# GpSimd takes the add after the gated projection and v's scale; norms, seeds and weight sums change places

## What was changed

- ple: VectorE's product gate * projection goes to SBUF, and GpSimd adds it to h. GpSimd casts the next stage's first weights between these adds. The projection's bank is free after the product.
- sg: GpSimd multiplies the normalised v (now f32) by its scale before the mixing matmul, so that the step after it is one add per half (2 instructions of 512 columns for 8 of 128).
- Order: the next mixer's second-tile norm is applied inside the mixer, after the work that its first tile needs; conv begins with other groups; the statistics of norms come one step later in mix and fin; the reciprocal root is read from PSUM for most norms; p's loads come after the second set of ffn_w_down; DOWN_LAST, the T sums and the act sums of the first quad change places; the load of Ln's table is asked for elsewhere.
- x's second tile is loaded after two weight pieces instead of four.

```diff
-SLAG = 2
+SLAG = {"mix": 3, "ffn": 2, "fin": 3}
-DOWN_LAST = ("P1", "P2", "P8", "P9", "P5", "P6", "P7", "P3")
-APPLY_AT = {3: (0, 1), 4: (2, 3), 5: (4, 5), 6: (6, 7)}
+DOWN_LAST = ("P1", "P8", "P2", "P9", "P5", "P6", "P7", "P3")
+APPLY_AT = {"ffn": {3: (0, 1), 4: (2, 3), 5: (4, 5), 6: (6, 7)},
+            "mix": {4: (0, 1), 5: (2, 3), 6: (4, 5), 7: (6, 7)}}
+PLE_APPLY_AT = {4: (0, 1), 5: (2, 3, 4), 6: (5, 6, 7)}
...
-                if q == 0:
+                if q == 1:
                     pv = pT[L].rearrange("(kc p) t -> p kc t", p=128)
...
+        def rstd_in_sbuf(norm, t):
+            return t == 1 and (norm[0] == "ffn" or norm[0] == "mix" and norm[2] % 2 == 1)
... conv on TensorE
+                if L == 0:
+                    part("C", 0, 0)
+                    part("C", 1, 0)
+                    for kc in range(KC):
+                        norm_stat(("mix", b, 0), 1, kc)
+                    for name in "XB":
+                        part(name, 0, 0)
+                        part(name, 1, 0)
+                else:
+                    part("C", 0, 0)
+                    part("X", 0, 0)
+                    norm_rest(("mix", b, L))
+                    part("B", 0, 0)
+                    for name in "CXB":
+                        part(name, 1, 0)
... sg on VectorE
+                    for half in range(2):
+                        v.tensor_tensor(
+                            out=act[:, 4 * half:4 * half + 4, csl],
+                            in0=ps[:, 6 + half, :].rearrange("p (a b) -> p a b", a=4),
+                            in1=Rt[:, half * 512:(half + 1) * 512].rearrange("p (a b) -> p a b", a=4),
+                            op=ALU.add).then_inc(*at.inc("act", "mix", b, L, tc, half))
                 for tc in range(NCH):
                     stats_of(tc)
+                    if tc == 0:
+                        apply(norm, 1, range(4), h, h_key)
+                    if tc == 1:
+                        apply(norm, 1, range(4, KC), h, h_key)
... gate_up on VectorE
-                hn_sums(norm, ("T3", "T4"))
+                hn_sums(norm, ("T3",))
...
-                    act_sums(b, L, i - 1, ("T1", "T3", "T2", "T4"))
+                    if i > 1:
+                        act_sums(b, L, i - 1, ("T1", "T3", "T2", "T4"))
                     seed_c("g", 0)
                     seed_c("u", 3)
+                    if i == 1:
+                        hn_sums(norm, ("T4",))
... ple on VectorE
-                        v.tensor_tensor(out=ps[:, bank, 0:TT], in0=ps[:, bank, 0:TT],
-                                        in1=tmp[tmp_of["pm", b, L, t, dc]][:], op=ALU.mult).then_inc(
+                        v.tensor_tensor(out=gate[:], in0=ps[:, bank, 0:TT], in1=gate[:], op=ALU.mult).then_inc(
                             *at.inc("pm", b, L, t, dc))
-                        w.wait_ge(*at.when("pm", b, L, t, dc))
-                        v.tensor_tensor(out=h[:, dc, tl(t)], in0=ps[:, bank, 0:TT], in1=h[:, dc, tl(t)],
-                                        op=ALU.add).then_inc(*at.inc("h", "ple", b, L, t, dc))
-                        if t == 0 and 2 <= dc < 6:
-                            apply(("ple", b, L), 1, (2 * dc - 4, 2 * dc - 3), h, h_down)
-                        norm_between(norm, t, dc, h_key)
-                apply(norm, 1, range(KC), h, h_key)
+                if norm[0] == "fin":
+                    apply(norm, 1, range(KC), h, h_key)
... GpSimd, new
+            def ple(b, L):
...
+                for n in range(2 * KC):
+                    t, dc = n // KC, n % KC
+                    w.wait_ge(*at.when("pm", b, L, t, dc))
+                    g.tensor_tensor(out=h[:, dc, tl(t)], in0=h[:, dc, tl(t)],
+                                    in1=tmp[tmp_of["hp", "ple", b, L, t, dc]][:], op=ALU.add).then_inc(
+                        *at.inc("hp", "ple", b, L, t, dc))
+                    if n == 0 and L % 2 == 0:
+                        mask(b, L + 1)
+                    if 1 <= n < 1 + 2 * len(uses):
+                        cast(by_use[uses[(n - 1) // 2]], (n - 1) % 2)
+            def gained(b, L, tc):
+                w.wait_ge(*at.when("vhat", b, L, tc))
...
+                g.tensor_tensor(out=vg[tc % 2], in0=vhat[tc % 2], in1=gainb, op=ALU.mult).then_inc(
+                    *at.inc("vg", b, L, tc))
...
+                    if use[0] == "u":
+                        gained(use[1], use[2], use[3] - 1)
+                    if use[0] == "out" and use[2] % 2 == 1 and use[3] < 2:
+                        gained(use[1], use[2], 3 + use[3])
...
-                if u.get("use") == ("convX", 0, 0, 0):
+                if u.get("use") == ("convC", 0, 0, 0):
                     load_x(0, 1)
```

More of the change, by code:

```diff
@@ L204, in build_program @@
         zb = [scr[:, z0 + i * 2 * (TB + 2):z0 + (i + 1) * 2 * (TB + 2)].bitcast(F32) for i in range(2)]
[L205 removed]
+        vg = [scr[:, i * D:(i + 1) * D] for i in range(2)]
         Rt = scr[:, 2 * D:4 * D].bitcast(F32)
[L207 to L208 removed]
+        gainb = scr[:, 4 * D:6 * D].bitcast(F32)
+        vhat = [scr[:, (6 + 2 * i) * D:(8 + 2 * i) * D].bitcast(F32) for i in range(2)]
+        wsT = scr[:, 10 * D:11 * D]
+        sm = scr[:, 11 * D:11 * D + 2 * 40].bitcast(F32)
         stats = sm[:, 0:24].rearrange("p (a b c) -> p a b c", a=2, b=2)
@@ L322, in build_program @@
                     units.append({"kind": "x", "b": b + 1, "pieces": []})
+        sg_unit = {(u["b"], u["L"]): n for n, u in enumerate(units) if u["kind"] == "sg"}
         pnum = {}
@@ L398, in norm_stat @@
                 if kc == KC - 1:
-                    reader[bank] = (("hn", norm, t, KC - 1) if t == 0 else ("rstd", norm, t),)
+                    reader[bank] = (("rstd", norm, t) if rstd_in_sbuf(norm, t) else ("hn", norm, t, KC - 1),)
             def norm_between(norm, t, dc):
-                n = t * KC + dc
-                if n >= SLAG:
-                    norm_stat(norm, (n - SLAG) // KC, (n - SLAG) % KC)
+                n = t * KC + dc - SLAG[norm[0]]
+                if n >= 0:
+                    norm_stat(norm, n // KC, n % KC)
             def norm_rest(norm):
-                for kc in range(KC - SLAG, KC):
+                for kc in range(KC - SLAG[norm[0]], KC):
                     norm_stat(norm, 1, kc)
@@ L432, in conv @@
                         for ci in range(2):
[L433 to L444, removed]
+                            if (cp, t) != (0, 0):
+                                for name in "CXB":
+                                    part(name, 2 * cp + ci, t)
                 out_proj(b, L, lambda t: ("conv", b, L, KC - 1, t))
@@ L630, in norm_stat2 @@
                 if q == 3 and d == 1:
-                    reader[bank] = (("hn", norm, t, KC - 1) if t == 0 else ("rstd", norm, t),)
+                    reader[bank] = (("hn", norm, t, KC - 1),)
             def p_proj(b, L, t, dc):
@@ L705, in rstd_of @@
                 w.wait_ge(*at.when("full", "st", norm, t, KC - 1))
-                sc.activation(out=ps[:, 6 + t, 0:TT], in_=ps[:, 6 + t, 0:TT], func=AF.Ln, bias=epsr[:, 0:1]).then_inc(
-                    *at.inc("ln", norm, t))
+                bank = ps[:, 6 + t, 0:TT]
+                sc.activation(out=bank, in_=bank, func=AF.Ln, bias=epsr[:, 0:1]).then_inc(*at.inc("ln", norm, t))
                 w.wait_ge(*at.when("ln", norm, t))
-                if t == 0:
-                    out = ps[:, 6, 0:TT]
-                else:
+                out = bank
+                if rstd_in_sbuf(norm, t):
                     out = rs[:]
@@ L775, in sg @@
             def sg(b, L):
-                def lnr_of(tc):
+                for tc in range(NCH):
+                    bank = 2 * (tc % 3)
                     pr = tc % 2
@@ L924, in apply @@
                 w.wait_ge(*at.when("rstd", norm, t))
+                rstd = rs[:] if rstd_in_sbuf(norm, t) else ps[:, 6 + t, 0:TT]
                 for kc in kcs:
@@ L989, in conv, with z_of, y_of, a_of @@
                 w.wait_ge(*at.when("zpad", b, L))
+                def z_of(cc, t):
+                    ci = cc % 2
+                    t0 = t * TT
+                    w.wait_ge(*at.when("full", "convX", b, L, cc, t))
+                    w.wait_ge(*at.when("tc", b, L, cc, t))
+                    if cc >= 2:
+                        w.wait_ge(*at.when("y2", b, L, cc - 2, 1))
+                        w.wait_ge(*at.when("tap0", b, L, cc - 2, 1))
+                        if b + 1 < NB:
+                            w.wait_ge(*at.when("zhalo", L, cc - 2))
+                    v.tensor_tensor(out=zb[ci][:, 2 + t0:2 + t0 + TT], in0=ps[:, 3 * ci + 1, 0:TT],
+                                    in1=tmp[tmp_of["z", b, L, cc, t]][:], op=ALU.mult).then_inc(
+                        *at.inc("z", b, L, cc, t))
+                def y_of(cc, t):
+                    ci = cc % 2
+                    t0 = t * TT
+                    c1 = C_CONVW + j * 24 + 8 + cc
+                    c2 = C_CONVW + j * 24 + 16 + cc
```

(98 more changed lines are left out.)

171 lines of the change are left out of this document (72 added, 99 removed).

## What the kernel has to compute

```python
D_MODEL, SEQ, DEPTH, CHUNK, D_FF, PLE_DIM = 1024, 2048, 4, 128, 2816, 256

def rms_norm(x, g):  return x * lax.rsqrt(mean(x * x) + 1e-6) * g
def layer_norm(x, g, b):  return (x - mean(x)) * lax.rsqrt(var(x) + 1e-5) * g + b

def short_conv_mixer(h, w_in, w_conv, w_out):            # layers 0, 2
    b_gate, c_gate, xx = split(h @ w_in, 3)
    return (b_gate * causal_depthwise_conv(c_gate * xx, w_conv)) @ w_out

def spatial_gating_mixer(h, w_in, v_gain, v_bias, w_s, b_s, w_out):   # layers 1, 3
    u, v = split(h @ w_in, 2)
    v = layer_norm(v, v_gain, v_bias)                    # in chunks of 128 positions:
    mixed = einsum("gts,bcsgd->bctgd", tril(w_s), v) + b_s
    return (u * mixed) @ w_out

for i in range(DEPTH):
    h = h + mixer(rms_norm(h, mix_norm[i]))
    h = h + (silu(hn @ w_gate) * (hn @ w_up)) @ w_down   # hn = rms_norm(h, ffn_norm[i])
    gate = sigmoid(rms_norm(h, ple_norm[i]) @ ple_w_gate[i])
    h = h + gate * (p[i] @ ple_w_proj[i])
return rms_norm(h, final_norm)
```

## Where the time went without the edit

| | us |
|---|---|
| median of 3 runs (lowest, highest) | 3104.64 (3101.81, 3107.23) |
| the profiled execution: time, span of its slowest core | 3100.39, 3098.6 |
| spans of its eight cores | 3073.4 to 3098.6 |
| granted TensorE clock, mean of the slowest core | 0.973 |
| TensorE busy | 2869.4 (93%) |
| VectorE busy | 1983.7 (64%) |
| ScalarE busy | 1358.9 (44%) |
| GpSimd busy | 922.6 (30%) |

### One profiled run, no edit

One profiled execution on the slowest core, in us unless ns is written; L12 is line 12 of the kernel. 1 busy time (PEld: TensorE's weight loads), 2 busy tenths in 40 slices (PEclk: granted clock), 3 DMA queues, 4 the chain that ended last, 5 costly groups with the idle time before them and its releaser, 6 DMA issues.

```text
span 3098.6 us, 45350 instructions; the slowest of 8 cores (3073.4 to 3098.6 us)
## 1 busy us (share of the span) xinstructions
PE 2869.4 (93%) x13088; PEld 1275.5 (41%) x13088; DVE 1983.7 (64%) x3232; ACT 1358.9 (44%) x2073; POOL 922.6 (30%) x852
## 2 busy tenths in 40 slices
PE   5999989999899998999979999799998999989997
PEld 2444434444344443444324444344443444334443
DVE  4577475765557757576555775757655676566756
ACT  2365233643336433363433643337342473425624
POOL 3134320343203431134310343113431134401340
PEclk9999999999999999999989999899999999989999
DMA  8256541566325663356642565325662356713562
GB/s 245 82 148 194 169 143 57 170 193 207 96 82 169 200 187 98 91 182 201 207 150 82 166 199 182 107 82 167 205 193 90 96 171 200 214 55 112 174 197 89
DMA packets 437886, 468.62 MB, mean 151 GB/s; under 512 B 14608, under 2 KB 416144, under 8 KB 437648
## 3 DMA queue, kind: packets, MB, share of 16 engines
q1 hardware_dynamic: 437648, 465.72, 49.1%
HBM read 457.27 MB, written 8.39 MB: 150 GB/s over the span
## 4 chain that ended last, share of the span: by engine, by line
PE 73%; DVE 11%; DMA 5%; issue 5%; ACT 4%; POOL 1%; DVEq 0%; ACTq 0%; SPq 0%; POOLq 0%
PE ps L495 40%; PE ps L387 27%; DVE hn L929 5%; DMA stg<-ffn_w_down 4%; PE ps L512 4%; DVE ps L1238 2%; PE ps L396 1%; POOL wbuf L1277 1%; PE ps L627 1%; DMA stg<-conv_w_in 1%; ACT hT L696 1%; ACT L706 1%; ACT L896 1%; DVE act L938 1%; DVE h L1242 1%
## 5 line engine op out<-in xcount | busy, mean ns | idle before, releaser
L1277 POOL CAST wbuf<-stg 128x1024 bf16<-128x1024 f32 x496 | 516.3, 1063 | 1042.5 <-PE ps L387 576.8
L387 PE MATMUL ps<-hn,wbuf 128*128 128x512 bf16 x3072 | 711.7, 389 | 60.8 <-DVE hn L929 40.1
L495 PE MATMUL ps<-hn,wbuf 128*128 128x512 bf16 x2560 | 617.3, 379 | 0.1
L495 PE MATMUL ps<-hT,wbuf 128*128 128x512 bf16 x1920 | 477.0, 379 | 11.6 <-DVE ps L1154 9.9
L387 PEld LDWEIGHTS ps<-hn,wbuf 128*128 128x128 bf16 x3072 | 304.1, 100 | 435.1 <-issue 101.7
L696 ACT ACTIVATE hT<-h 128x512 bf16<-128x512 f32 x384 | 232.3, 625 | 466.4 <-DVE h L983 247.7
L495 PEld LDWEIGHTS ps<-hn,wbuf 128*128 128x128 bf16 x2560 | 249.3, 98 | 305.4 <-issue 7.1
L495 PE MATMUL ps<-act,wbuf 128*128 128x512 bf16 x1496 | 347.8, 387 | 25.2 <-DVE h L1207 18.7
L1285 POOL TENSOR_TENSOR wbuf<-wbuf 128x512 bf16<-128x512 bf16 x160 | 188.6, 1179 | 609.3 <-ACT wbuf L736 609.3
L736 ACT ACTIVATE wbuf<-stg 128x1024 bf16<-128x1024 f32 x352 | 352.3, 1048 | 0.0
L1289 POOL TENSOR_TENSOR wbuf<-wbuf 128x512 bf16<-128x512 bf16 x160 | 193.4, 1209 | 355.7 <-DVE wbuf L974 354.6
(11 more groups left out here) (81 smaller groups left out, 2834.5 us busy)
## 6 DMA issues: line engine op xcount, KB each, us to landing
stg<-ffn_w_gate SPq DMA_DIRECT2D x176, 512.0 KB, 4.7
stg<-ffn_w_up SPq DMA_DIRECT2D x176, 512.0 KB, 5.9
stg<-ffn_w_down SPq DMA_DIRECT2D x160, 512.0 KB, 5.6
stg<-conv_w_in SPq DMA_DIRECT2D x96, 512.0 KB, 5.6
stg<-ple_w_gate SPq DMA_DIRECT2D x64, 512.0 KB, 5.6
stg<-sg_w_in SPq DMA_DIRECT2D x64, 512.0 KB, 6.1
stg<-conv_w_out SPq DMA_DIRECT2D x32, 512.0 KB, 5.0
stg<-sg_w_out SPq DMA_DIRECT2D x32, 512.0 KB, 5.3
```

The lines of the kernel that those rows point to most:

```text
L387: i = pe.matmul(ps[:, bank, 0:TT], lhs(k), rhs(k), start=(k == 0), stop=(k == n - 1))
L495: i = pe.matmul(ps[:, bank, 0:TT], lhs[:, k, :], rhs[:, k, :], start=(p in ("P1", "P5", "P8") and k == 0), stop=(k == n - 1), skip_group_c ...
L1277: g.tensor_copy(out=wbuf[:, d0:d0 + rows * cols], in_=stgs[s % NSTG][:, 0:rows * cols]).then_inc(*at.inc("cast", n, p))
```

## Forecast, written ahead of the run

TensorE was taken to bound the kernel, with its idle time to be won: five waits give 101 us, less 16 for GpSimd's lag in sg, net 85 us, so about 3020 us, range 2978 to 3062.

## Measured

Run time went down by 3.4%.

Ratio of the changed kernel's time to the time before: 0.9655, 95% interval [0.9627, 0.9683]. Of 3104.64 us that makes 2997.5 us, 107 us less; the profiled execution took 2997.64 us. Executions in which cores of a die were granted a lower clock throughout long stretches are left out of such ratios, and a time of "undisturbed cores" is the median span of all cores whose mean granted clock was at least 0.97.

What follows compares the result with a forecast made beforehand.

Steps and rivals of the forecast that it cites:

- TensorE's idle time is what can be won: Whole kernel: TensorE bounds it, its idle time lies mostly in ple and where a mixer begins; five waits hold 171.1 us.
- the sum: Whole kernel: five gains together 101 us, less 16 us for GpSimd's lag in sg, net 85 us.
- Statistics waiting for squares of h: TensorE's statistics wait 63.6 us; add taken off VectorE and one more step for the statistics win 38 us.
- Waits for the normalised hn: Waits of 40.1 us, longest at both passes' starts; other group order, earlier x tile and earlier norms win 17 us.
- The first mixer group's wait for the last add: Mixer start: 24.1 us waiting for the add to h to free its bank; the product frees it now, 16 us won.
- sg's bias sums behind eight norm steps: sg mixers: 24.6 us waiting for VectorE's bias sums, which now go ahead of eight norm steps; 20 us won.
- GpSimd's lag with v's scale: sg: multiply and two casts take 4.5 us against about 4 a chunk; about 4 us lost per mixer, 16 in four.
- Weight sums in down behind p's loads: down: 18.7 us hang on weight sums whose loads stood behind p's; p now comes later, 10 us won.
- The way to the other side: GpSimd's f32 operations take twice as long: ple loses 56 us, sg some 70, ending near 3130 us; slower: 0.06.

## Afterwards

### Why the prediction held, and which of its terms did not

The forecast was 3020 us (2978 to 3062) and the time is 2997.5: 107 us won where 85 were forecast. The main cause of the outcome is that GpSimd's add takes work off VectorE, which in ple was slower than TensorE step for step, so that TensorE waited for it there and where the next mixer began. With only the add given back to VectorE, the changed kernel took 49.6 us longer (span 3045.7 for 2996.1): a step of VectorE in ple then takes 2.73 us beside 2.37 of TensorE, and 1.91 without the add. But the add is not enough: put alone into the kernel before, it made undisturbed cores 5 us faster (3074.9 for 3080.3). VectorE's eight norm steps still stood ahead of what TensorE waited for next, and they took 7.73 us beside GpSimd's casts where they had taken 5.39 (waits of 0.56 + 8.41 us instead of 3.89 + 6.07). The second part is down, where the later loads of p and the new order there, put alone into the kernel before, made undisturbed cores 21.0 us faster (3061.5 for 3082.5). On undisturbed cores the whole change is worth 95.5 us (2987.0 for 3082.5) and the add, given back, 55.6 (3042.6 for 2987.0). Some 19 us are left for the other new orders, if the parts add up; none of these was tried alone.

Point by point, TensorE's waits over the whole span, slowest cores:

- That TensorE's idle time is what can be won held in the main: it fell from 229.2 to 155.1 us, by 74.1 where the sum had 85.
- Statistics waiting for squares of h, 38 us forecast, because the add leaves VectorE and the statistics get one more step: 13.1 (63.6 to 50.5), and 29.9 on core 1 of the same execution. The first half of the reason was wrong. These waits are longer with the add on GpSimd: put alone into the kernel before, it raised them to 70.0 us, and with the add back on VectorE the changed kernel has 26.9 (and longer waits elsewhere). The forecast compared only lengths on GpSimd, add and cast against a step of TensorE, and those held (1.27 + 1.07 = 2.34 us against 2.37). It put at nothing that an add stands behind a cast or mask whose load has not landed: four such waits make 22.3 of the 50.5 us.
- Waits for the normalised hn, 17 forecast: 12.2 (40.1 to 27.9). The forecast gave them to new orders and to x's earlier load; but with all of these in place and the add back on VectorE they are 55.7, so this gain needs the add's move, too.
- The first mixer group's wait for the last add, 16 forecast: 13.6 (24.1 to 10.5). Its size held, its mechanism did not. The forecast said that the product now frees the PSUM bank; with the bank freed at the product but the add on VectorE, 31.4 us of such waits were there and the span was 52.7 us longer than the changed kernel's. How early VectorE gets to the product decides when the bank is free.
- sg's bias sums behind eight norm steps, 20 forecast: that wait went altogether (24.6 us), but half the norm steps, then the other half, now stand ahead of VectorE's first mixed step, and the mixing matmul's waits rose from 11.7 to 36.0 us, 21.2 of them for VectorE. With v's scale taken off GpSimd the mixing matmul still waited 37.7 us, which points to VectorE's order as the cause; that was read from the rows, and another order was not tried. Here a step of the forecast failed: it counted what moves ahead and not what that puts behind.
- GpSimd's lag with v's scale, a loss of 16 forecast: 14.8 us of waits for it, at 2.45 us a multiply (2.36 estimated). What the lag costs the kernel is not shown: with the scale back on VectorE the time did not change (2991.5 and 2997.5 for 2997.5 us), but VectorE's mixed step then takes 2.16 us instead of 1.29.
- Weight sums in down behind p's loads, 10 forecast: 17.9 (18.7 to 0.8), and 6.6 us of waits for ScalarE's seed, which the forecast left out, went with the new order of down's last products.
- What the sum lacked is TensorE's busy time, which fell by 28.4 us (2869.4 to 2841.0) for the same matmuls. An estimated 17 of them are the clock: after a 5.31 us wait 16 matmuls took 6.07 us at a granted clock of 0.50 (1.2 GHz), and 3.62 at 1.00 (2.4 GHz), and TensorE was busy at 0.50 for 114.7 us before and 80.5 after. With the idle time that makes 102.5 us from span to span. That 2997.5 lies within the range is therefore partly luck: the waits were counted 11 us too high, and 28 us of busy time were not counted.
- The way to the other side, GpSimd's f32 operations at twice the price, did not come: the add took 1.27 us for 1.18 expected. (Its 0.7 us a step was too low by the forecast's own figures: 2 x 1.18 + 1.06 - 2.55 = 0.87.)

### What to carry to other kernels

Compare the step of each helping engine with the step of the engine that bounds the kernel: moving 0.7 us of work was worth 50 us where it took the helper's step across that line (from 2.73 us to 1.91, with 2.37 between them) and the next stage's order let it count, and 5 us without that order. When work moves ahead in an in-order queue, ask which wait hangs on what is now behind it, and test an offload together with the order that it needs, not only alone. When work moves to another in-order queue, ask also what already stands in that queue and what it waits for: here adds came to stand behind casts that waited for loads. Count a wait of several microseconds on TensorE at its length plus the slow matmuls that follow.

### What the runs showed of the hardware

VectorE's norm step slows beside GpSimd by where its operands lie. With the reciprocal root in SBUF four steps took 6.66 us while GpSimd multiplied and cast, and 2.74 us earlier in the same mixer with GpSimd idle for most of them; with the root in PSUM two steps took 1.40 us while GpSimd added. Eight steps with the root in SBUF took 5.39 us with GpSimd idle (the kernel before) and 7.73 us beside its casts (GpSimd's add put alone into that kernel). The Trainium skill, SBUF — State Buffer, section "Who interferes with whom", says that a VectorE instruction with two SBUF inputs contends with a GpSimd instruction that reads SBUF, and that one with at most one SBUF input, outside the 2-port perf modes, doesn't. The trace agrees.

Two cores of a die can be granted 0.81 of the clock for over 100 us while the other cores of the chip run at 1.00: cores 4 and 5 when the kernel before had p's loads later, and their spans were 3094.2 and 3094.9 us, those of the other six 3060.7 to 3073.8. It began in a conv mixer and ended in the gate_up behind it, where TensorE hardly pauses, and is neither of the two levels seen elsewhere. The Trainium skill, TensorE: Matmul & The Clock Gate, Part 1, names a 13/16 state for a whole die; the trace has that value, but on two cores of the die. The two kernels that differ from the one before only in down had a core below a mean clock of 0.97 in 19 of 20 executions, the kernel before on the same chip in 11 of 19; why is open.
